# Index scores of a sparse-attention layer in two bursts around one weight tile

### What is the reference?

```python
p = h @ w_in                     # cq, ckv, k_idx, w_idx, mq, mk, mv, ga, gb
rel = relu(einsum('bqhd,bsd->bqhs', q_idx, k_idx))
score = einsum('bqhs,bqh->bqs', rel, w_idx)
score = where(key_pos <= t, score, -inf)
_, idx = top_k(score, 128)
...
# branch A attends to the keys of idx, branch B to its causal block(s)
y = sigmoid(ga) * y_dsa + sigmoid(gb) * y_moba
```

### Which lines change?

The twelve index score products go in two bursts of six, through six PSUM banks, with unit U_QKV+7 between the bursts. ScalarE rounds the high part of unit U_QKV+9 between the relus of the first burst and those of the second. VectorE makes the low part of that unit between the sixth and the seventh accumulation. The selections that follow go as 2, 3, 3, 3, 3 steps with the low parts of U_QKV+10 to U_GATE+1 between these groups; the last group has no low part behind it.

```diff
+        IS_BANK = (0, 1, 4, 5, 6, 7)
...
             pe.wait_ge(lat_dve, 15)
-            n = 0
-            for c in range(1, QT):
-                for h in range(IDX_HEADS):
-                    if n >= 3:
-                        pe.wait_ge(is_relu, n - 2)
+            pe.wait_ge(evac, 10)
+            def index_scores(burst):
+
+                for n in range(6 * burst, 6 * burst + 6):
+                    c, h = 1 + n // IDX_HEADS, n % IDX_HEADS
+                    if burst:
+                        pe.wait_ge(is_relu, n - 5)
                     o = 64 * (h % 2)
-                    nc.tensor.matmul(ps[:, 4 + n % 3, 0:(c + 1) * P], qi[o:o + 64, h // 2, c * P:(c + 1) * P],
+                    nc.tensor.matmul(ps[:, IS_BANK[n % 6], 0:(c + 1) * P], qi[o:o + 64, h // 2, c * P:(c + 1) * P],
                                      ki[o:o + 64, 0:(c + 1) * P], start=True, stop=True).then_inc(is_psum, 1)
-                    n += 1
-            for q in range(7, 12):
+
+            index_scores(0)
+            single(U_QKV + 7)
+            index_scores(1)
+            for q in range(8, 12):
+                if q < 10:
+                    pe.wait_ge(is_relu, 6 + q - 7)
+                elif q == 11:
+                    pe.wait_ge(is_relu, 3 * IDX_HEADS)
                 single(U_QKV + q)
...
-            def relus():
-
-                n = 0
-                for c in range(1, QT):
-                    for h in range(IDX_HEADS):
-                        act.wait_ge(is_psum, n + 1)
-                        if n >= 3:
-                            act.wait_ge(is_acc, n - 2)
-                        nc.scalar.activation(relu[:, n % 3, 0:(c + 1) * P], ps[:, 4 + n % 3, 0:(c + 1) * P], ACT.Relu,
-                                             scale=(IDX_HEADS * 64) ** -0.5).then_inc(is_relu, 1)
-                        n += 1
+            def relus(burst):
+
+                for n in range(6 * burst, 6 * burst + 6):
+                    w = (1 + n // IDX_HEADS + 1) * P
+                    act.wait_ge(is_psum, n + 1)
+                    if n >= 3:
+                        act.wait_ge(is_acc, n - 2)
+                    nc.scalar.activation(relu[:, n % 3, 0:w], ps[:, IS_BANK[n % 6], 0:w], ACT.Relu,
+                                         scale=(IDX_HEADS * 64) ** -0.5).then_inc(is_relu, 1)
...
                 if q == 11:
-                    relus()
+                    relus(0)
+                    hi_u(act, U_QKV + 9)
+                    relus(1)
...
-                if q >= 3:
+                if q >= 3 and q != 11:
                     hi_u(act, u + 2)
...
+                if n == 6:
+                    lo_u(dve, U_QKV + 9)
+                dve.wait_ge(is_relu, n + 1)
...
-            for q in range(7, 12):
-                for i in range(3):
+            for q in range(8, 13):
+                for i in range(2 if q == 8 else 3):
                     select(selected)
                     selected += 1
-                lo_u(dve, U_QKV + q + 2)
+                if q < 12:
+                    lo_u(dve, U_QKV + q + 2)
```

More of the change, by code:

```diff
@@ L1571, in _ @@
             lo_u(dve, U_QKV + 8)
-            n = 0
-            for c in range(1, QT):
+            for n in range(3 * IDX_HEADS):
+                c, h = 1 + n // IDX_HEADS, n % IDX_HEADS
                 w = (c + 1) * P
[L1576 to L1585, removed]
+                sc = score[:, c - 1, 0:w]
+                if n == 6:
+                    lo_u(dve, U_QKV + 9)
+                dve.wait_ge(is_relu, n + 1)
+                if h == 0:
+                    nc.vector.tensor_scalar(sc, relu[:, n % 3, 0:w], widx[:, c, 0:1], None, ALU.mult).then_inc(is_acc, 1)
+                else:
+                    dve.wait_ge(is_acc, n)
+                    nc.vector.scalar_tensor_tensor(sc, relu[:, n % 3, 0:w], widx[:, c, h:h + 1], sc,
+                                                   ALU.mult, ALU.add).then_inc(is_acc, 1)
             def select(i):
```

### What did one profiled run look like?

The page is one execution under the profiler, slowest core; times in us unless marked ns, Lnnn a source line. Parts: engine busy times, 40 slices in busy tenths (PEclk is TensorE's granted clock), DMA queues, the critical chain, the costliest instruction groups (busy, mean ns, idle before and its releaser), DMA issues.

```text
span 1138.6 us, 14794 instructions
## 1 busy us (share of the span) xinstructions
PE 1120.9 (98%) x5449; PEld 910.2 (80%) x5449; DVE 559.9 (49%) x904; ACT 502.7 (44%) x870; POOL 181.6 (16%) x114
## 2 busy tenths in 40 slices
PE   7999999999999999999999999999999999999998
PEld 5678888888888888877777788887888888888887
DVE  3544444544444465589984527677333333332232
ACT  5565656465444434245565554444233222322233
POOL 0055354444333501000000000040000000000000
PEclk9999999999999999999999999999999999999999
DMA  9845655665555224222221223322332332333221
GB/s 313 281 148 189 222 178 169 194 222 180 176 175 175 76 72 139 56 56 75 53 59 38 57 74 93 92 75 74 121 100 74 111 111 74 105 122 102 83 70 75
DMA packets 159100, 138.26 MB, mean 121 GB/s; under 512 B 3551, under 2 KB 157522, under 8 KB 159058
## 3 DMA queue, kind: packets, MB, share of 16 engines
q1 hardware_dynamic: 130948, 109.38, 31.0%
q10 hardware_dynamic: 28110, 28.32, 7.6%
HBM read 135.59 MB, written 2.10 MB: 121 GB/s over the span
## 4 chain that ended last, share of the span: by engine, by line
PE 94%; DVE 3%; ACT 2%; issue 0%; DMA 0%; ACTq 0%
PE ps L373 28%; PE ps L375 28%; PE ps L374 28%; PE ps L1192 2%; PE ps L1227 2%; PE ps L1205 1%; DVE w_lo L352 1%; PE ps L1034 1%; PE ps L504 1%; DVE nrm L430 0%; DVE h_lo L436 0%; PE ps L1150 0%; PE ps L656 0%; PE ps L654 0%; PE ps L655 0%; ACT prob L1392 0%
## 5 line engine op out<-in xcount | busy, mean ns | idle before, releaser
L352 DVE TENSOR_TENSOR w_lo<-raw,w_hi 128x1024 fp32r<-128x1024 f32 (+1 forms) x164 | 241.2, 1471 | 388.6 <-ACT w_hi L347 388.5
L373 PE MATMUL ps<-h_hi,w_hi 128*128 128x512 f32 x1008 | 399.2, 396 | 2.2 <-DVE h_lo L436 1.9
L375 PE MATMUL ps<-h_hi,w_lo 128*128 128x512 f32 x1008 | 393.5, 390 | 0.0
L374 PE MATMUL ps<-h_lo,w_hi 128*128 128x512 f32 x1008 | 393.0, 390 | 0.0
L347 ACT ACTIVATE w_hi<-raw 128x1024 fp32r<-128x1024 f32 (+1 forms) x164 | 183.7, 1120 | 368.8 <-PE ps L375 367.8
L373 PEld LDWEIGHTS ps<-h_hi,w_hi 128*128 128x128 f32 x1008 | 189.6, 188 | 49.2 <-issue 7.8
L375 PEld LDWEIGHTS ps<-h_hi,w_lo 128*128 128x128 f32 x1008 | 189.5, 188 | 40.3
L374 PEld LDWEIGHTS ps<-h_lo,w_hi 128*128 128x128 f32 x1008 | 189.7, 188 | 37.6 <-issue 0.2
L373 PE MATMUL ps<-g_hi,w_hi 128*128 128x512 f32 x330 | 129.8, 393 | 0.2 <-issue 0.2
L375 PE MATMUL ps<-g_hi,w_lo 128*128 128x512 f32 x330 | 128.6, 390 | 0.0
L374 PE MATMUL ps<-g_lo,w_hi 128*128 128x512 f32 x330 | 128.5, 389 | 0.0
(11 more groups left out here) (221 smaller groups left out, 1016.2 us busy)
## 6 DMA issues: line engine op xcount, KB each, us to landing
raw<-in_w_ffn SPq DMA_DIRECT2D x42, 1024.0 KB, 5.4
ada<-in_w_ada ACTq DMA_DIRECT2D x27, 1024.0 KB, 5.1
raw<-in_w_ffn SPq DMA_DIRECT2D x16, 1408.0 KB, 6.2
raw<-in_w_in SPq DMA_DIRECT2D x64, 256.0 KB, 3.2
ada<-in_w_ada SPq DMA_DIRECT2D x16, 512.0 KB, 8.8
raw<-in_w_out SPq DMA_DIRECT2D x16, 256.0 KB, 3.1
x_tok<-in_x SPq DMA_DIRECT2D x4, 512.0 KB, 4.7
raw<-in_w_ffn SPq DMA_DIRECT2D x8, 256.0 KB, 7.8
```

Of the source, the lines that this page charges most:

```text
L352: nc.vector.tensor_tensor(tiles_of(w_lo[j % SPL], nk), raw_of(f, j, nk), tiles_of(w_hi[j % SPL], nk).bitcast(F32), ALU.subtract).then_inc( ...
L373: nc.tensor.matmul(ps[:, bank, :], hi, rhs_hi, start=start, stop=False)
L374: nc.tensor.matmul(ps[:, bank, :], hi, rhs_lo, start=False, stop=False)
L375: return nc.tensor.matmul(ps[:, bank, :], lo, rhs_hi, start=False, stop=stop)
```

### How long did it take before?

| | |
|---|---|
| device time, median of 3 | 1139.06 us (1138.75 to 1142.0) |
| profiled execution: time, span | 1140.5 us, 1138.6 us |
| TensorE busy | 1120.9 us, 98% |
| VectorE busy | 559.9 us, 49% |
| ScalarE busy | 502.7 us, 44% |
| GpSimd busy | 181.6 us, 16% |
| chain that ended last | TensorE 94%, VectorE 3%, ScalarE 2% |
| granted TensorE clock, mean | 0.998 |

### What did the forecast say?

TensorE sets the pace around the index scores, then VectorE's chain joins it: accumulations 4.7 us later, a selection step and low part dropped, first bias about 2.1 us later, end +2.0 us; forecast 1141.0 us, range 1138.3 to 1143.3.

### Faster or slower?

New time over old: 1.0018, so close to no change.

The changed kernel takes 1141.74 us (median of 18, 1140.17 to 1145.72) against 1139.6 us for the kernel before (median of 18, 1138.41 to 1142.0) on the same chip. The ratio is 1.0018 with a 95% interval of 1.0011 to 1.0026, which is 1.3 to 3.0 us more. The prediction was 1141.0 us.

The account below looks back on a forecast made before the run.

Parts of the forecast that it names:

- TensorE alone gains at the score products: At the index score products, TensorE's stretch was 7.42 us; TensorE alone would win about 1.2 us.
- the length of the bursts: At the score products: about 2.3 us for the first burst of six, 3.6 us for the second.
- VectorE ends the accumulations 4.7 us later: At the index score accumulations: they end at 500.6 us instead of 495.97 us, 4.7 us later.
- the rounding and the low part ahead of the seventh accumulation: Between sixth and seventh accumulation: ScalarE rounds a tile (about 1.3 us), then VectorE makes the low part (1.1 us).
- one selection step and one low part fall out: Between accumulations and first attention bias: a step (about 1.5 us) and low part (1.1 us) go; first bias about 2.1 us later.
- the lateness is on the path: At the third attention step's scores: they already wait 0.17 us behind VectorE's biases, so the later first bias moves the end.
- TensorE only waited longer at the attention: At the third attention step's scores: TensorE arrives earlier and only waits longer, so its gain of about 1.2 us is not kept.
- The way to a clearly slower time: At attention: late biases separately delay first transposes and tiles behind; about 5 us lost, 1144 us; slower by over 0.3%: 0.15.
- The selection step that was left for later: At the seventh to eighth attention step: the dropped selection step returns where VectorE has idle time.
- the end moves by 2.0 us: At the kernel's end: the first bias's lateness of 2.1 us, less a little, gives +2.0 us.

### Why was the prediction right?

The main cause is VectorE's late stream: VectorE stands idle for 3.07 us between the accumulations of the two bursts, because the weight tile between them must end first, and in the changed kernel the first attention bias starts 1.61 us later than before, counted from the rounding that precedes the scores, and the third attention step's scores start 1.59 us later. The whole kernel became 0.18% slower (0.11% to 0.26%; 1141.74 against 1139.6 us), where 1141.0 us was forecast; among executions of like granted clock it was slower by 1.8 to 2.0 us. Taking two selection steps (2.97 us) out of VectorE's stream ahead of attention, and nothing else, turned the changed kernel to 1139.06 us, 0.11% faster than the kernel before (0.03% to 0.20%). Putting two such steps into the kernel before, and nothing else, made it 0.33% slower (0.20% to 0.45%), 1143.59 us.

- That TensorE alone gains at the score products was right, and the size was off: 1.2 us were forecast, and TensorE came to the attention 2.9 us earlier. The term that was mis-sized is the length of the bursts. I started from three products that took 1.13 us with their drain and came to 2.3 and 3.6 us; by columns alone they would give 2.6 and 4.1 us, and I gave no source for the smaller figures. The bursts took 1.71 and 2.57 us up to the next tile. TensorE's larger gain did not move the total, because TensorE only waited longer at the attention, as forecast.
- That VectorE ends the accumulations 4.7 us later held in kind; it was 4.1 us. The second burst could start 7.4 us behind the first instead of 7.8 us, again by the length of the first burst. Then the rounding and the low part ahead of the seventh accumulation, which end 3.07 us of idle time of VectorE, cost what was forecast (2.4 us from the second burst to the next accumulation, 2.5 us forecast).
- That one selection step and one low part fall out of the stretch between the accumulations and the first bias and give 2.6 us back was right: 4.11 less 1.61 is 2.5 us.
- That the lateness is on the path, because the third step's scores waited 0.17 us already, was right and carried the forecast. I named only that wait. In the run TensorE waited in four places, 1.53, 0.72, about 0.4 and 1.73 us, all behind VectorE's biases of the first two attention steps, so that they did not add to the lateness but shared it out: 2.9 us of TensorE's gain and 1.6 us of loss are 4.5 us, and the four waits 4.4 us. With both bursts ahead of the weight tile and VectorE's order as before, TensorE gained 1.4 us and lost them in a wait of 1.60 us at the same scores, which started 52.37 us behind the rounding that precedes the index scores, as before. The kernel took 1140.72 us, 0.09% more than the kernel before (0.00% to 0.18%), and 0.1 to 0.3 us more among executions of like clock.
- The way to a clearly slower time, a loss of about 5 us because the late biases hold up the first transposes and the tiles behind them separately, did not come: nothing was held up twice. The selection step that was left for later went into the eighth attention step for nothing; with two more of them moved there, TensorE's timeline shows no wait behind the third step's scores, and from them to the end it took 600.0 us, against 600.1 us in the kernel before.
- That the end moves by 2.0 us was somewhat too much for the path, which moved by 1.6 us; of these 0.4 us most is the mis-sized first burst. The measured +2.1 us (1.3 to 3.0) does not tell the two apart; that it lies within 0.1 us of the forecast shift is in part luck.

The Trainium skill, "Perfetto Trace Analysis", Optimization Strategies, advises to optimise the engines that block the critical path when the matmul engine waits for them. This trace agrees: 2.9 us won on TensorE brought nothing while 4.4 us of waits on VectorE's chain stood behind them.

### What carries over to other kernels?

Before an engine at 98% is given a shorter stretch, look at the next place where it waits, and how little: a wait of 0.17 us says that another engine's chain arrives at the same moment, and here everything that TensorE won ahead of it (2.9 and 1.4 us) was lost there, since that chain was not shortened too. A burst that is split around other work saves waits on the engine that issues it, and delays the consumer by a good part of that other work (4.1 us here, for a tile of 5.4 us); count the consumer's chain up to its next meeting point. Work of the consumer that has room later (here selection steps) is the thing to move, and two steps decided the sign.

### What did the runs show of the hardware?

- A change of the kind of product costs a short stretch. The weight loads, which follow each other within 0.04 us inside a weight tile, stand still for 0.35 us ahead of the first burst of score products, which use 64 rows of the array in turn, and for 0.54 us behind it. By the Trainium skill, "TensorEngine Tiling (Array Packing)", Tiling Modes, a change of the mode drains the array; the trace agrees.
- The records of short products overlap much, so that their sum is no measure of their time. The twelve records of the first burst last 402 ns on the mean (eight, 256 columns) and 482 ns (four, 384 columns), 5.1 us in sum, and took 1.78 us, a ratio of 2.9; the 24 records of a weight tile (512 columns, 390 ns each) last 9.4 us in sum and take 5.44 us, a ratio of 1.7; twelve transposes over all 128 rows (128 columns, 272 ns each) last 3.3 us in sum and took 1.47 us, a ratio of 2.2. Rows and columns differ together, so what the use of half the rows adds is not shown.
- The granted clock fell in five of the six profiled executions, in stretches in which TensorE was recorded as busy. Means of five microseconds: from 440 us 0.66 in the kernel before, 0.53 and then 0.79 in the kernel before with two steps fewer, 0.74 and 0.92 in the changed kernel with two steps fewer (and 0.73 and 0.93 from 10 us), 0.71 and 0.95 with the bursts joined; from 540 us 0.70 and 0.96 in the kernel before with two steps more; and none in the kernel after up to 1135 us. In the kernel before the clock was 0.50 (1.2 GHz) from 441 to 444 us, behind sums of one column and short transposes from 438.3 to 441.5 us, and products of a weight tile then started 0.43 us apart instead of 0.23 us. The kernel after ran the same products at 1.00, so what brings the fall about stays open. It cost 1.3 to 2.8 us in the three executions where it came at 440 us alone (the rounding that precedes the index scores started at 486.00, 486.17 and 487.54 us instead of 484.70 us), and about 1.6 us at 540 us (10.84 instead of 9.27 us between two steps' scores). A change of this size is not read from two spans, which were both 1138.6 us here, but from many executions, and from starts counted from a common event.
